# Other places in VectorE's order for the weight sums of the down projections

### What does this kernel compute?

```python
D_MODEL, BATCH, SEQ = 2048, 4, 2048
D_FF = 5632

def swiglu(h, w_gate, w_up, w_down):
    return (jax.nn.silu(h @ w_gate) * (h @ w_up)) @ w_down

def reference(...):
    ...                                   # norm, gated conv mixer, pooling mixer, merge
    x = x + merged @ w_o[l]
    h2 = rmsnorm(x, norm2_g[l])
    x = x + swiglu(h2, w_ffn_gate[l], w_ffn_up[l], w_ffn_down[l])
    return rmsnorm(x, final_g)
```

### What does the change do?

In the "dn" units weight sums are put ahead of a pending activation sum in the list, and the numbers taken in the seven places are other ones. Counted over a unit's two groups the same five weight sums are made. With three sums ahead of the difference before (1 and 2), there are now two at most; in the second group of a chunk's later units one sum goes to place 3. The activation sum of the next chunk's first blocks, which was made at the end of the chunk's first unit, is made at the end of its second unit.

```diff
             if u[0] == "dn":
-                if u[2] == 0 and g == 0:
-                    k = (0, 0, 0, 1, 0, 0, 1)[s]
+                if s == 0:
+                    line.sort(key=lambda what: what[0] != "w")
+                if g == 0:
+                    k = ((0, 0, 0, 1, 1, 0, 0) if u[2] == 0 else (1, 1, 0, 0, 0, 0, 0))[s]
                 elif u[2] == 0:
-                    k = (1, 2, 0, 0, 0, 0, len(line))[s]
+                    k = (1, 1, 0, 0, 0, 0, 1)[s]
                 else:
-                    k = (1, 1 if g == ng - 1 else 2, 0, 0, 0, 0, len(line) if g == ng - 1 else 0)[s]
+                    k = (1, 1, 0, 1, 0, 0, len(line))[s]
                 steps.append(take(k))
```

### What did one profiled run look like?

How to read it: one execution, slowest core, us unless ns; L and a number is a source line. 1 busy time by engine, 2 the same in 40 slices (tenths; PEclk the granted TensorE clock), 3 DMA queues, 4 the chain that set the end, 5 groups by cost and what they waited for, 6 DMA issues and landing times.

```text
span 1461.4 us, 22147 instructions; the slowest of 8 cores (1458.2 to 1461.4 us)
## 1 busy us (share of the span) xinstructions
PE 1426.6 (98%) x6866; PEld 646.9 (44%) x6866; DVE 1056.8 (72%) x1642; ACT 306.4 (21%) x506; POOL 306.1 (21%) x317
## 2 busy tenths in 40 slices
PE   8999999999999999999999999999999999999995
PEld 3444444444444444444444444444444444444442
DVE  4877888776677778476766886688668867886445
ACT  3611111222111223330011111111111111111143
POOL 0300000000000046530000440044004400440066
PEclk9999999999999999999999999999999999999998
DMA  9834345455544595434444444444444444444435
GB/s 232 172 64 87 59 81 95 85 85 86 95 76 82 128 248 98 87 58 87 87 87 87 87 85 89 87 79 84 89 88 78 85 88 88 85 84 88 89 71 209
DMA packets 26175, 143.18 MB, mean 98 GB/s; under 512 B 3024, under 2 KB 3280, under 8 KB 11472
## 3 DMA queue, kind: packets, MB, share of 16 engines
q0 software_dynamic: 17568, 116.40, 44.4%
q1 hardware_dynamic: 8496, 25.37, 5.2%
HBM read 249.77 MB, written 8.39 MB: 177 GB/s over the span
## 4 chain that ended last, share of the span: by engine, by line
PE 93%; DVE 2%; ACT 1%; issue 1%; DMA 1%; DVEq 0%; SPq 0%; ACTq 0%
PE ps L513 92%; PE ps L535 1%; DMA arena<-x_t 1%; DVE arena L1194 1%; ACT arena L1456 0%; DVE arena L931 0%; DVE arena L1275 0%; DVE arena L1125 0%; ACT arena L1660 0%; DVE arena L1149 0%; DVE arena L1073 0%; DVE arena L1187 0%; ACT L1688 0%; ACT L1432 0%; DVE arena L1170 0%
## 5 line engine op out<-in xcount | busy, mean ns | idle before, releaser
L513 PE MATMUL ps<-arena 128*128 128x512 bf16 x6384 | 1385.9, 379 | 9.7 <-DVE arena L1125 6.0
L513 PEld LDWEIGHTS ps<-arena 128*128 128x128 bf16 x6384 | 622.2, 98 | 771.0 <-issue 32.8
L931 DVE TENSOR_TENSOR arena<-arena 128x1024 bf16<-128x1024 bf16 x450 | 320.5, 743 | 2.4 <-DMA arena<-wpack 2.4
L1732 POOL DMA_DIRECT2D arena<-wpack x105 | 57.1, 543 | 788.6 <-PE ps L513 768.4
L1149 DVE TENSOR_TENSOR arena<-arena,ps 128x512 f32<-128x512 f32 x106 | 72.7, 686 | 100.9 <-PE ps L513 100.9
L1524 ACT COPY arena<-ps 128x512 f32<-128x512 f32 x106 | 61.7, 582 | 261.4 <-PE ps L513 180.8
L1125 DVE TENSOR_TENSOR arena<-ps,arena 128x512 f32<-128x512 f32 x106 | 72.6, 685 | 41.6 <-PE ps L513 34.4
L1073 DVE TENSOR_TENSOR arena<-ps,arena 128x512 f32<-128x512 f32 x95 | 65.1, 685 | 41.9 <-PE ps L513 41.9
L1043 DVE TENSOR_TENSOR arena<-ps,arena 128x512 f32<-128x512 f32 x96 | 64.9, 685 | 34.1 <-PE ps L513 30.7
L1131 DVE TENSOR_TENSOR arena<-ps,arena 128x512 f32<-128x512 f32 x106 | 72.9, 688 | 21.8 <-PE ps L513 18.3
L1170 DVE TENSOR_TENSOR arena<-ps,arena 128x512 f32<-128x512 f32 x95 | 65.1, 686 | 29.3 <-PE ps L513 29.3
(11 more groups left out here) (107 smaller groups left out, 646.0 us busy)
## 6 DMA issues: line engine op xcount, KB each, us to landing
arena<-wpack POOLq DMA_DIRECT2D x106, 1024.0 KB, 9.1
arena<-x_t SPq DMA_DIRECT2D x8, 1024.0 KB, 15.6
arena<-x_t SPq DMA_DIRECT2D x16, 512.0 KB, 18.1
out<-arena SPq DMA_DIRECT2D x32, 256.0 KB, 2.8
arena<-wpack POOLq DMA_DIRECT2D x16, 320.0 KB, 4.1
arena<-x_t SPq DMA_DIRECT2D x1, 128.0 KB, 2.4
prm<-sparams SPq DMA_DIRECT2D x1, 64.0 KB, 2.9
pos_sb<-pos SPq DMA_DIRECT2D x1, 8.0 KB, 12.3
```

The lines of the kernel that those rows point to most:

```text
L513: ins = pe.matmul(out, lhs(k), rhs(k), start=(k == first), stop=(k == last), skip_group_check=True)
L931: v.tensor_tensor(out=weight(n, name), in0=q[a], in1=q[c], op=op).then_inc(VD.h, VD.up("w", n, i))
L1732: g.dma_start(out=ba(RAW[wslot(n)], sz), in_=wpack[:, off:off + sz]).then_inc(LW[wslot(n)].h, LW[wslot(n)].up(n))
```

### What were the times without the change?

| | |
|---|---|
| time, median of 3 runs | 1462.29 us (1462.01 to 1462.7) |
| the profiled execution's own time | 1462.92 us |
| its span on the slowest core | 1461.4 us (8 cores: 1458.2 to 1461.4) |
| TensorE busy | 1426.6 us, 98% |
| VectorE busy | 1056.8 us, 72% |
| ScalarE, GpSimd busy | 306.4 and 306.1 us, 21% each |
| share of the chain that ended last | TensorE 93%, VectorE 2% |
| granted TensorE clock, mean of each core | 0.993 to 0.995 |

### What did the forecast say?

TensorE sets the time, waiting for VectorE in the down projections; of 2.9 us lost a chunk 1.3 stays, so 1.6 gained in each of four chunks, some 6 us: 1456.5 us, in 8 of 10 cases 1453 to 1460.5.

### What happened to the run time?

Run time stayed within half a per cent, down by 0.34%.

The changed kernel takes 1457.16 us (median of 7 runs, 1456.71 to 1458.4), the kernel before, timed beside it, 1462.12 us: a ratio of 0.9966, 95% interval 0.9956 to 0.9975, or 4.96 us less. The profiled execution's span fell from 1461.4 to 1456.4 us. TensorE is busy 98% as before, so the gain cannot be read from the busy share. In some executions of the experiments one die showed a lower granted clock (down to 0.81 in place of 0.99) and the time was longer; every time given here is the median of the other executions.

A forecast was written before the change was run, and what follows sets the result against it.

The forecast's parts named there:

- The main cause: Down projections: a group's fifth product on TensorE cannot start before VectorE's difference (line 1125) is done; those waits total 6.0 us.
- Where the time lay: In the down projections, where TensorE waits for VectorE; some 6 us were to be gained there over four chunks.
- The losses before, 2.9 us a chunk: Down groups before the change: 0.44 us lost with three sums ahead, second group 0.89, third 1.16, seventh another 0.44.
- a second 0.44: Down projections, seventh group of a chunk: claimed to lose 0.44 us before the change and nothing after it.
- What stays, 1.3 us a chunk: Down groups after the change: second keeps 0.3 us, third about 0.3, seventh nothing, fifth loses about 0.7.
- 1.6 us gained in each of four chunks: Down projections: of 2.9 us lost in a chunk 1.3 stays, so 1.6 gained in each, some 6 us in all.
- The way to the other side: Sum behind fourth product collides with GpSimd's adds, 0.5 us delay in 12 groups, about 1466 us; slower given 0.05.

### Why was the prediction right, and where its sum was off?

The change makes the kernel 4.96 us faster (1462.12 to 1457.16, ratio 0.9966, interval 0.9956 to 0.9975); forecast were 1456.5 us and a gain of about 6. **The main cause is the one forecast:** in the down projections TensorE's fifth product of a group cannot start before VectorE's difference has read the bank that it overwrites, and with three weight sums ahead of that difference VectorE comes too late. Taking one of the three from ahead of it brings TensorE back to its pace where nothing else stands there. The pace is 6.05 us a group, taken from one interval to the next, that is, from the start of the subtraction behind a fifth product to the start of the next one; what an interval has over 6.05 is called its loss here. Shown by an opposite edit: with the changed kernel's sums, but one sum of each later unit's second group put ahead of the difference again, 12 groups lost 0.28 us each on average, 3.4 us in all in the trace, and the kernel took 1460.3 us (ratio 0.9986, 0.9977 to 0.9995). Not the number of sums in a group counts but how many stand ahead of the difference.

- **Where the time lay: right.** The intervals of the four down phases shrink by 4.88 us in the trace; the units between them keep their 12.09 us.
- **The losses before, 2.9 us a chunk: close.** In the first chunk they were 0.89, 1.16 and 0.44 us in the second, third and fifth group, as read. The seventh had 0.29 (its interval is 6.34 us), not a second 0.44. That makes 2.8 us, 2.6 in the next two chunks and 1.8 in the fourth.
- **What stays, 1.3 us a chunk: the sum was nearly right (1.44 in the first chunk, 1.3 in the next two, by the same intervals), its terms were not, and that they cancelled was luck.** The second group was to keep 0.3 and kept nothing: its unit's first group makes its second sum at place 4 now and no longer ahead of the second group's difference, which the prediction left out. Place 6, where that sum was made before, lies between the additions of lines 1170 and 1073, not behind the second of them, and places 0 and 1 behind line 1073; so four weight sums stood ahead of that difference before (one at 811.65 us and three at 812.85), and two do after. The third was to keep 0.3 and kept about 0.6: the weight sum at the end of the second group, counted at 0.6 us, took 0.99, and three weight sums, not two, stand ahead of its difference. The fifth was to lose 0.7 and lost 0.71 to 0.86.
- **"1.6 us gained in each of four chunks": this is the step that failed most, a term sized wrong.** Three chunks gave 1.32 to 1.34, the fourth 0.89. It has no activation sum (the last chunk's down projection, which would need it, is not done in seven products), so its third group had lost only 0.32 before (interval 6.37 us in place of 7.21), and loses 0.68 after the change (6.73), with a weight sum newly put at the end of the group ahead, which takes 0.99. Its fifth group loses 0.34 after the change though no activation sum stands ahead of it; why stays open. Three times 0.27 and once 0.7 are the 1.5 us between the 6.4 of that sum and the 4.88 of the trace.
- **The way to the other side** (the sum moved behind the fourth product meets GpSimd's adds and delays all behind it by 0.5 us in 12 groups): the meeting came about, the delay hardly. The sum took 1.32 us in place of 0.68, but it stands where VectorE had 0.96 us of idle time, so the next subtraction was 0.18 late. With the sum left out altogether the time was the same (ratio 0.9966). In the trace of that run about 0.4 us a chunk came back in three chunks, at the fifth group, the one that has an activation sum ahead of it as well; 1.1 us were lost in the fourth chunk by two sums that took 2.36 in place of 1.28 us, the second of them beside an add of GpSimd.

The parts of the change are of very different worth. With the first unit of each chunk changed alone the kernel took 1461.14 us (ratio 0.9991, 0.998 to 1.0001), 1.0 us less in the down phases: TensorE's gap of 0.74 us in the second group went, but the sum pushed out of that group stood ahead of the next difference, with a gap of 1.05. With the later units changed alone it took 1458.24 us (ratio 0.997), 4.4 us less in the down phases: nearly all of the gain. What the change left on the table is in part the activation sum that it moved ahead of the fifth group: deferred into the gate and up unit, it gave 2.1 to 2.25 us more in the trace (1455.88 us against 1458.05 for the changed kernel on the same chip).

### What carries over to other kernels?

Where one engine must read a buffer before another may refill it, count the work that stands ahead of that read, from the last result that the reader had to wait for, and price each stage by the interval between two like instructions: it shows stalls of 0.3 us that a busy share of 98% hides. Work taken from that stretch must go to one that has idle time, or to another stage; put at the end of the same group it stands ahead of the next group's read. And do not multiply a stage by its count before looking at the last one, which may lack a part of the work.

### What did the runs show of the hardware?

Bf16 sums with both inputs in SBUF slow down beside GpSimd's adds, and these slow down too. GpSimd's timeline after the change, core 1, around the sum that took 1.32 us (827.02):

```profile
826.52 1.27 POOL L1792 TENSOR_TENSOR arena<-arena 128x512 f32<-128x512 f32 x1 [2.00 <-DVE arena L1127]
827.75 1.72 POOL L1795 TENSOR_TENSOR arena<-arena 128x512 f32<-128x512 f32 x1
829.43 1.26 POOL L1807 TENSOR_TENSOR arena<-arena 128x512 f32<-128x512 f32 x1
```

The sum takes 1.32 us where it takes 0.68 alone, the add that overlaps its end 1.72 where another takes 1.27. VectorE's instructions with one input from PSUM, beside the same adds (lines 1151 and 1045 at 828.26 and 828.86), keep their 0.67 and 0.68 us. So the places behind the difference, which also sets GpSimd's adds going (the first add above ends its wait on line 1127), are the cheap ones for TensorE but the dear ones for such sums. The Trainium skill, "GPSIMD Engine Reference", section "1. Specifications", says that GpSimd's SBUF interfaces are shared with VectorE, with contention against VectorE instructions in a 2-port perf mode or with two SBUF inputs. The trace agrees for sums with two SBUF inputs, with 1.32 against 0.68 us.
